# Two-layer decoder trunk on 8 cores: the opening's large transfers on one queue in order of need, a third buffer for x, and an own order of work for head 0

**Profile.** How to read it: one execution, slowest core, us unless ns; L and a number is a source line. 1 busy time by engine, 2 the same in 40 slices (tenths; PEclk the granted TensorE clock), 3 DMA queues, 4 the chain that set the end, 5 groups by cost and what they waited for, 6 DMA issues and landing times.

```text
span 1281.2 us, 29082 instructions; the slowest of 8 cores (1273.0 to 1281.2 us)
## 1 busy us (share of the span) xinstructions
PE 1158.3 (90%) x9188; PEld 654.3 (51%) x9320; DVE 837.1 (65%) x1488; ACT 726.9 (57%) x1231; POOL 665.0 (52%) x520
## 2 busy tenths in 40 slices
PE   0279999999999999999769999999999999979995
PEld 0136665666666666566535455644444444434442
DVE  0137777777777777777726666257676676775775
ACT  1255766777766677777524556366666666641222
POOL 1015767777776777777745657012222212124787
PEclk9979999999999999999979999999999999999998
DMA  8924444333342222232182662031321103020453
GB/s 179 243 70 67 68 68 67 57 52 51 50 63 34 35 34 35 35 51 34 26 169 77 183 189 99 17 67 34 57 43 35 35 2 79 6 83 32 150 158 122
DMA packets 21604, 94.66 MB, mean 74 GB/s; under 512 B 3280, under 2 KB 3536, under 8 KB 17744
## 3 DMA queue, kind: packets, MB, share of 16 engines
q0 software_dynamic: 9792, 47.32, 23.7%
q1 hardware_dynamic: 11664, 45.48, 10.7%
HBM read 123.33 MB, written 16.78 MB: 109 GB/s over the span
## 4 chain that ended last, share of the span: by engine, by line
PE 77%; DMA 8%; POOL 4%; issue 4%; DVE 3%; ACT 3%; DVEq 0%; ACTq 0%; SPq 0%; POOLq 0%
PE pair L696 11%; PE bank L723 9%; PE pair L518 9%; PE bank L764 8%; PE pair L544 8%; PE pair L505 8%; PE pair L529 8%; DMA sb_oT<-ada_w 3%; PE pair L781 3%; DMA sb_arena<-x 3%; PE pair L794 2%; PE bank L557 2%; DMA sb_arena<-hg_w_out 1%; PE bank L599 1%; PE bank L804 1%
## 5 line engine op out<-in xcount | busy, mean ns | idle before, releaser
L696 PE MATMUL pair<-sb_arena,sb_oT 128*128 128x512 bf16 x1001 | 228.4, 387 | 5.2 <-DMA sb_arena<-hg_w_out 3.7
L356 POOL TENSOR_TENSOR sb_arena<-sb_arena,sb_den 128x512 f32<-128x512 f32 x64 | 66.7, 1042 | 279.5 <-DVE sb_den L1298 279.5
L696 PEld LDWEIGHTS pair<-sb_arena,sb_oT 128*128 128x128 bf16 x1024 | 101.7, 99 | 126.6 <-issue 13.3
L201 POOL TENSOR_TENSOR sb_arena<-sb_arena 128x512 f32<-128x512 f32 x64 | 68.1, 1064 | 147.3 <-DVE sb_arena L1123 142.5
L1276 DVE TENSOR_TENSOR sb_arena<-sb_arena 128x1024 bf16<-128x1024 bf16 x124 | 91.9, 741 | 71.1 <-ACT sb_arena L1047 70.8
L1047 ACT ACTIVATE sb_arena<-pair 128x1024 bf16<-128x1024 f32 x124 | 126.5, 1020 | 20.2 <-PE pair L781 17.3
L341 POOL TENSOR_TENSOR sb_arena<-sb_arena 128x1024 f32<-128x1024 f32 x32 | 84.0, 2625 | 86.9 <-ACT sb_arena L1014 86.8
L518 PE MATMUL pair<-sb_hT,sb_arena 128*128 128x512 bf16 x497 | 122.0, 389 | 7.2 <-ACT sb_arena L873 6.4
L544 PE MATMUL pair<-sb_arena,sb_hT 128*128 128x128 bf16 x2048 | 125.0, 221 | 0.0
L529 PE MATMUL pair<-sb_hT,sb_arena 128*128 128x512 bf16 x510 | 122.0, 382 | 1.1 <-DVE sb_arena L1114 0.2
L505 PE MATMUL pair<-sb_hT,sb_arena 128*128 128x512 bf16 x480 | 116.3, 384 | 7.2 <-DVE sb_hT L1097 4.1
(11 more groups left out here) (113 smaller groups left out, 2065.9 us busy)
## 6 DMA issues: line engine op xcount, KB each, us to landing
out<-sb_arena SPq DMA_DIRECT2D x32, 512.0 KB, 2.9
sb_oT<-ada_w POOLq DMA_DIRECT2D x12, 1024.0 KB, 15.0
sb_arena<-sw_w_in POOLq DMA_DIRECT2D x9, 1024.0 KB, 9.3
sb_oT<-xT SPq DMA_DIRECT2D x4, 2048.0 KB, 16.2
sb_arena<-hg_w_fz POOLq DMA_DIRECT2D x16, 512.0 KB, 8.7
sb_arena<-hg_w_qv POOLq DMA_DIRECT2D x16, 512.0 KB, 6.1
sb_arena<-x SPq DMA_DIRECT2D x16, 512.0 KB, 7.4
sb_arena<-out SPq DMA_DIRECT2D x16, 512.0 KB, 4.6
```

The lines of the kernel that those rows point to most:

```text
L696: mm = pe.matmul(banks[(tt % 2) * 2 + nb], oT[:, e, tt * 128:(tt + 1) * 128], w[:, nb * 512:(nb + 1) * 512], start=(e == 0), stop=(e == 15))
```

**Starting point.**

| | us |
|---|---|
| median of 3 runs | 1375.56 |
| lowest, highest | 1287.11, 1411.0 |
| profiled execution | 1282.23 |
| its span, slowest core | 1281.2 |
| TensorE busy in the span | 1158.3 (90%) |
| VectorE, ScalarE, GpSimd busy | 837.1, 726.9, 665.0 |

**Reference program.**

```python
for layer in range(DEPTH):                      # 2 layers
    mod = c_act @ ada_w[layer] + ada_b[layer]   # c_act = silu(c)
    shift, scale, gate = split(mod, 3)
    h = x * (1.0 + scale) + shift
    if layer % 2 == 0: y = hgrn2_mixer(h, ...)  # q|f|i|z = h @ w_in, 16 heads of 128
    else:              y = swa_mixer(h, ...)    # window 128, 32 query heads, sinks, ALiBi
    x = layer_norm(ALPHA * x + (1.0 + gate) * y, ln_g, ln_b)

# hgrn2_mixer, per head: S_t = diag(f_t) S_{t-1} + k_t v_t^T ; o_t = S_t^T q_t
#   f = lb + (1 - lb) * sigmoid(fx) ; k = (1 - lb) * sigmoid(-fx)
#   out = (rms_norm(o) * norm_w * silu(z)) @ w_out
```

**Modification.** The four blocks of `xT` go from SyncE's queue to GpSimd's, among the weights: `ada_w` 0, 1, 2, `xT` 0, `ada_w` 3, `wFZ` 0, `xT` 1, `wQV` 0, `xT` 2, and, once TensorE has used the first two `ada_w` blocks, `xT` 3 in their place, then `wFZ` 1 and the distances. A third buffer for `xT` lies where `uu` and `rs` are later. The scan's mask and the float32 identity get semaphores of their own, so ScalarE's first wait no longer counts them; the float32 identity is loaded after `xT` 3. The periods h = -2 and -1 are replaced on every engine by a list written for head 0.

```diff
+        xTs += [f32v(61, 4096).rearrange("p (c n) -> p c n", n=512),
+                oTf[:, 0:8192].bitcast(F32).rearrange("p (c n) -> p c n", n=512)]
...
+        def pool_xT(b):
+            pool.dma_start(out=xTs[b], in_=xT_d[b].rearrange("p (c n) -> p c n", n=512)).then_inc(ld_xT[b], 16)
...
         def pool_program():
             pool.dma_start(out=ident_b[:], in_=ident_d).then_inc(ld_id, 16)
             pool.dma_start(out=tri_b[:], in_=tri_d).then_inc(ld_tri, 16)
+            pool_w_ada(ada0[0], ld_ada0[0], 0)
+            pool_w_ada(ada0[1], ld_ada0[1], 1)
+            pool_w_ada(ada0[2], ld_ada0[2], 2)
+            pool_xT(0)
+            pool_w_ada(ada0[3], ld_ada0[3], 3)
+            pool_w_FZ(0)
+            pool_xT(1)
+            pool_w_QV(0)
+            pool_xT(2)
+            pool.wait_ge(mod_half, 1)
+            pool_xT(3)
+            pool_w_FZ(1)
             pool.dma_start(out=distm[:], in_=dist_d).then_inc(ld_dist, 16)
-            for j in range(4):
-                pool_w_ada(ada0[j], ld_ada0[j], j)
-            for h in range(-2, 17):
+            pool_gd(0)
+            pool_kt(0)
+            pool_kh(0)
+            pool_gd(1)
+            pool_kt(1)
+            pool_M(0)
+            for h in range(17):
                 pool_period(h)
...
-            sp.dma_start(out=smask[:], in_=smask_d).then_inc(ld_cst, 16)
-            sp.dma_start(out=ident_f[:], in_=ident_d).then_inc(ld_cst, 16)
-            sp.dma_start(out=xTs[0], in_=xT_d[0].rearrange("p (c n) -> p c n", n=512)).then_inc(ld_xT[0], 16)
-            sp.wait_ge(ld_ada0[1], 16)
-            sp.dma_start(out=xTs[1], in_=xT_d[1].rearrange("p (c n) -> p c n", n=512)).then_inc(ld_xT[1], 16)
-            for b in range(2, 4):
-                sp.wait_ge(h0a_ok, 4 * (b - 1))
-                sp.wait_ge(h0d_ok, 4 * (b - 1))
-                sp.dma_start(out=xTs[b % 2], in_=xT_d[b].rearrange("p (c n) -> p c n", n=512)).then_inc(ld_xT[b % 2], 16)
+            sp.dma_start(out=smask[:], in_=smask_d).then_inc(ld_sm, 16)
+            sp.wait_ge(ld_xT[3], 16)
+            sp.dma_start(out=ident_f[:], in_=ident_d).then_inc(ld_idf, 16)
...
+        def pe_first():
+            pe.wait_ge(ld_FZ[0], 16)
+            pe_F(0, th_ok, 0)
+            pe_Z(0, th_ok, 0)
+            pe_V(0, th_ok, 0)
+            pe_F(1, th_ok, 0)
+            pe_Z(1, th_ok, 2)
+            pe_F(2, th_ok, 1)
+            pe_Z(2, sz_ok, 1)
+            pe_F(3, v_ok, 1)
+            pe_Z(3, sz_ok, 2)
+            pe_F(4, th_ok, 3)
+            pe_Q(0, sz_ok, 4)
+            pe.wait_ge(th_ok, 4)
...
         def act_program():
-            act.wait_ge(ld_cst, 112)
+            act.wait_ge(ld_cst, 80)
...
             act_h0(0)
+            act_tF(0)
+            act_kp(0)
             act_h0(1)
-            for h in range(-2, 17):
+            act_tZ(0)
+            act_g(0)
+            act_tF(1)
+            act_kp(1)
+            act_h0(2)
+            act_tZ(1)
+            act_E2(0)
+            act_h0(3)
+            act_E1(0)
+            act_aa(0)
+            act_tF(2)
+            act_kp(2)
+            act_tZ(2)
+            act_g(1)
+            act_tF(3)
+            act_kp(3)
+            act_tZ(3)
+            act_E2(1)
+            act_g(2)
+            act_g(3)
+            act_E1(1)
+            act_tF(4)
+            act_tZ(4)
+            for h in range(17):
                 act_period(h)
...
             dve_h0(0)
             dve_h0(1)
-            for h in range(-2, 17):
+            dve_sz(0)
+            dve.wait_ge(ld_sm, 16)
+            dve_V(0)
+            dve_scan(0)
+            dve_h0(2)
+            dve_sz(1)
+            dve_h0(3)
+            dve_sz(2)
+            dve_scan(1)
+            dve.wait_ge(ld_tri, 16)
+            dve_sz(3)
+            dve_qt(0)
+            dve_kT(0)
+            for h in range(17):
                 dve_period(h)
```

More of the change, by code:

```diff
@@ L148, in build_program @@
         ld_ada0, ld_ada1 = [sem(f"ld_ada0{i}") for i in range(4)], [sem(f"ld_ada1{i}") for i in range(4)]
-        ld_xT = [sem(f"ld_xT{i}") for i in range(2)]
+        ld_xT = [sem(f"ld_xT{i}") for i in range(4)]
+        ld_sm, ld_idf, mod_half = sem("ld_sm"), sem("ld_idf"), sem("mod_half")
         ld_FZ, ld_QV = [sem("ld_FZa"), sem("ld_FZb")], [sem("ld_QVa"), sem("ld_QVb")]
@@ L499, in pe_F @@
                 pe.wait_ge(h0d_ok, 4 * i + 4)
-                if i > 0:
-                    pe.wait_ge(th_ok, i)
             if prev_at > 0:
@@ L512, in pe_Z @@
             h, i = U // 4, U % 4
-            if h == 0 and i > 0:
-                pe.wait_ge(sz_ok, i)
             if prev_at > 0:
@@ L678, in pe_start @@
                                        cactb[:, dc:dc + 1], start=(dc == 0), stop=(dc == 7))
+                if j == 1:
+                    mm.then_inc(mod_half, 1)
             mm.then_inc(mod_ps, 1)
+        def pe_first():
[12 more added lines that the diff above has]
+            pe.wait_ge(th_ok, 4)
         def pe_out(L, tt):
@@ L827, in pe_program @@
             pe.wait_ge(set_ok, 1)
+            pe_start()
+            pe_first()
             pe.wait_ge(ld_id, 16)
-            pe_start()
-            for h in range(-2, 17):
+            for h in range(17):
                 pe_period(h)
+            pe.wait_ge(ld_idf, 16)
             for tt in range(16):
@@ L859, in act_h0 @@
         def act_h0(b):
-            act.wait_ge(ld_xT[b % 2], 16 * (b // 2 + 1))
+            act.wait_ge(ld_xT[b], 16)
             for dc in range(0, 8, 2):
-                act.activation(hT[:, dc, b * 512:(b + 1) * 512], xTs[b % 2][:, dc, :], AF.Identity,
+                act.activation(hT[:, dc, b * 512:(b + 1) * 512], xTs[b][:, dc, :], AF.Identity,
                                bias=modfm[0][:, 0, dc:dc + 1], scale=modfm[0][:, 1, dc:dc + 1]).then_inc(h0a_ok, 1)
@@ L949, in act_period @@
             base = 4 * h
-            if h == -1:
-                act_h0(2)
             act_aa(base + 1)
@@ L961, in act_period @@
             act_tZ(base + 5)
-            if h == -1:
-                act_h0(3)
             act_aa(base + 2)
@@ L1093, in dve_h0 @@
         def dve_h0(b):
-            dve.wait_ge(ld_xT[b % 2], 16 * (b // 2 + 1))
+            dve.wait_ge(ld_xT[b], 16)
             for dc in range(1, 8, 2):
-                dve.tensor_scalar(hT[:, dc, b * 512:(b + 1) * 512], xTs[b % 2][:, dc, :],
+                dve.tensor_scalar(hT[:, dc, b * 512:(b + 1) * 512], xTs[b][:, dc, :],
                                   modfm[0][:, 1, dc:dc + 1], modfm[0][:, 0, dc:dc + 1], ALU.mult, ALU.add).then_inc(h0d_ok, 1)
@@ L1200, in dve_period @@
             base = 4 * h
-            if h == -1:
-                dve_h0(2)
             dve_N(base)
@@ L1217, in dve_period @@
             dve_sz(base + 5)
-            if h == -1:
-                dve_h0(3)
             dve_V(base + 2)
@@ L1353, in dve_program @@
             dve.wait_ge(mod_ok, 2)
-            dve.wait_ge(ld_tri, 16)
             dve_h0(0)
             dve_h0(1)
-            for h in range(-2, 17):
+            dve_sz(0)
[11 more added lines that the diff above has]
+            dve_kT(0)
+            for h in range(17):
                 dve_period(h)
```

**After the run.** The edit saved 1.1% of the run time.

| | before | after |
|---|---|---|
| median, us | 1331.82 (4 runs) | 1271.24 (4 runs) |
| lowest, highest, us | 1287.11, 1411.0 | 1269.75, 1273.03 |
| profiled execution, us | 1282.23 | 1271.29 |
| mean span of the 8 cores in the profiled execution, us | 1276.9 | 1264.6 |

The ratio is 0.9891, 95% interval [0.9875, 0.9907]; two runs of before, 1375.56 and 1411.0 us, were disturbed, so the medians in the table are not to be compared, and the ratio leaves them out. A second measurement of the same changed kernel beside other runs of before gave 0.9898 [0.9877, 0.9919]. The gain is 1.0 to 1.1%, some 13 us.

What follows compares the result with a forecast made beforehand. The prediction took transfers to bound the opening until about 70 us, then the chain tanh, Ln, scan, Exp, k. From the profiled 1282.23 us it subtracted 7 for an earlier first transpose, giving 1275 us; range 1260 to 1380.

Steps and rivals of the forecast that it cites:

- The forecast of 81 us for the first transpose: Opening, head 0: the first steady step starts at about 81 us against 89.17 before.
- the Exp E1 of block 0 near 72 us: Opening, block 0: with Ln, scan and gd done by x's landing, E1 comes near 72 us, against near 87.
- a list of 9 us behind it: ScalarE before the first steady step: 12 activations of 0.6 us and some table loads of 1.3.
- the bytes stay the same: Opening transfers: the change moves no more or fewer bytes; 18.9 MB for x and two projection weights.
- GpSimd's queue carries them as fast: Opening transfers: this queue alone reads 293 GB/s, so one queue in order of need costs little.
- the feared 100 us: Opening: x at 200 GB/s on GpSimd's queue ends near 100 us, start slips about 25; slower had chance 0.07.
- the early h is not passed on whole: Opening: h of block 0 starts near 41 us instead of 49, but this 8 us gain is only partly kept.
- The first term: Opening, up to the first transpose of head 0: a gain taken as 7 us.
- The second: Everything after the first transpose of head 0: no gain counted, as the change acts on the opening alone.
- transfers bound the opening until about 70 us: Opening: transfers set the pace until about 70 us, then the chain tanh, Ln, scan, Exp, k.
- the last x block is in, near 69 us: Opening transfers: all four x blocks with two projection weights are in near 69 us, where they were before.
- The slower case: Whole kernel: x at 200 GB/s slips the start by about 25 us, giving 1305 us; slower had chance 0.07.

Runs made afterwards that it cites:

- the part-changes: Against the kernel before: order alone 0.9940, transfers alone 0.9975, gap filled 0.9986; against the changed kernel: x on SyncE's queue, 1.0010 of the time before.

**Why the prediction was too small.**

**The main cause.** Most of the gain is made before the first transpose of head 0, which opens the steady order. It starts at 89.5 us before and at 79.7 to 81.2 in three traces of the changed program (means of 8 cores): 8.3 to 9.8 of some 13 us. In the kernel before, the Ln of block 0 stood 29 us behind the projection F that it needs; in the changed kernel it follows after 9.7 us, and F itself comes 6.8 to 7.9 us earlier. Two parts make this, the lists and the transfers. With the engines' new order alone, the transfers as before, it came at 84.0 and the kernel took 0.9940 of the time before; with the new transfers alone, the order as before, at 85.4 and 0.9975. Together they give 0.989 to 0.990; the two parts (5.5 and 4.1 us) add up to 9.6 at the transpose, and in the mean span of all runs to 12.5 us (8.3 and 4.2), where both together gave 13.8.

**What was right.** The forecast of 81 us for the first transpose was met (81.2 in the first trace, 79.9 in the second), but with luck: it was added up from the Exp E1 of block 0 near 72 us and a list of 9 us behind it, and E1 came at 69.6 and the list took 11.6. That the bytes stay the same and that GpSimd's queue carries them as fast was right as well: the last block of x was in at 66.8 us (mean of 8 cores), and the feared 100 us, by which the change would have been slower, did not come. That the early h is not passed on whole was right: with the transfers alone the first F starts 7 us earlier, and the first transpose 4.1.

**The step that failed: the sum.** The prediction read 89.17 and 81 us for the first transpose, put the gain there at 7 us for a difference of 8.2, and put all that follows the transpose at nothing. The first term measured 8.3 to 9.8 us. The second is not nothing: from the first to the second transpose the changed kernel takes 8.1 to 8.3 us, against 10.2. The prediction had cited the stretch from 80 to 100 us with a granted clock of 0.83 and 15.28 us of TensorE, but gave it no term, and that stretch held a loss of its own. TensorE waits 4.3 us ahead of the first transpose, and the eight matmuls of 512 columns behind it take 3.62 us instead of 1.89, at a granted clock of 0.50, the lower of its two levels (1.2 and 2.4 GHz). That this is the clock was tried by itself: with 18 matmuls without use in the gap of the kernel before, the time between the two transposes fell from 10.2 to 8.4 us, and the kernel took 0.9986 of its time. So 1.8 us of before are shown to be the clock.

The changed kernel is not free of this loss. Its gap, of 3.0 to 3.1 us on 22 of the 24 cores in its three traces, comes ahead of the eight matmuls of Q, and the first transpose starts behind them. They take 1.89 us on three of these 22 cores and 2.5 to 3.6 on the others; as the mean of all 24 it is 2.9, so that about 1 us of the clock's loss is now paid ahead of the first transpose, where it stands within the 79.7 to 81.2.

**The account of the 13.8 us** by which the mean span of three traces of the changed program (1264.6, 1262.7 and 1262.3 us) lies below the one trace of before (1276.9): 9.2 at the first transpose, 2.3 from there to the last transpose of layer 0 (this stretch takes 558.8 us before; 556.6, 556.4 and 556.4 after), 1.9 in the output projection and normalisation of layer 0, and 0.4 elsewhere. The 1.9 are not shown to come from the change: that stage took 144.1 us in the trace of before, 142.7, 142.8 and 141.3 in the three, and 141.0 to 143.2 in the part-changes, with no order in it. So 11.5 us are found in the opening and the first steps.

**A reason that was wrong on the way.** The prediction said that transfers bound the opening until about 70 us. The order alone, with the old transfers, gave the larger part. In the kernel before, ScalarE's list had the work on the third block of x ahead of the tanh of block 1, and the Ln of block 0 far behind both: the first Ln starts 29 us after the first F. With the new list it starts 9.4 to 9.7 us after it, whatever the transfers. The trace of before could have told: the first F is at 52.87 us, the third x block is worked on at 63.16 by an engine that had idled 3.86 us for it, and the Ln of block 0, which needs no block of x but the first, comes at 81.62 (core 0). That it is ScalarE's list, and not the lists of the other engines, is read from these traces; the new lists of all engines were only tried together.

**And the order of need.** The prediction worked out when the last x block is in, near 69 us, and counted ScalarE's list on from there. The landing of that block does not set the start by itself. With the changed kernel's lists and places for x, but x on SyncE's queue beside the weights on GpSimd's, the last block was in at 66.60 us (66.37 in the changed kernel, both core 0), yet the first transpose came at 91.9 and the kernel took 1.0010 of the time before: all that the new list brings was lost. The modulation's last weights were used at 47.46 us instead of 41.13, and the first F waited 9.49 us for its weights. The Trainium skill, page "DMA: Bandwidth & Descriptors", section "Queues, rings and completion order", says that each DMA engine takes turns between the queues that have work, packet by packet; this trace agrees in what it shows, since with two queues the modulation's weights, needed first, came 6.3 us later while the last block of x was in within 0.3 us of the same time. The third buffer, on the other hand, brings no gain that is seen: without it the kernel took 0.9904 of the time, with it 0.9898 in the same measurement.

**The range.** Its upper end, 1380 us, was set by the spread of the measured runs, not by the change. The slower case that it named, a start 25 us later, is put at 1305 us; 25 us more than 1282.23 are 1307. The four runs after lie between 1269.75 and 1273.03 us; a range worked out from the opening would have been enough.

**What stays open.** The mean span of all runs fell by 13.8 us (1276.0 to 1262.2) in the second measurement, and by 13.2 without the third buffer; where the 2 us beyond the 11.5 of the opening and the first steps are made is not known. The traces cannot tell, as the opening varies by over 1 us from trace to trace and the output stage by 3 us. By the slowest core, which sets the time, the gain is known less well, as the cores of a trace lie 7 to 14 us apart. What the separate semaphores of the constants bring, as a part of the new transfers, was not tried.

**What to carry to other kernels.**

At the start of a kernel, look for the engine whose fixed list holds work that needs a late transfer ahead of work that does not need it, and reorder the list; then give the transfers that list's order, on one queue. Neither part alone gave more than 0.6%, together they gave 1.0 to 1.1%, and the new list with transfers in the wrong order gave nothing. Where a row of the profile shows a lowered clock behind a gap, give it a term in the sum: here eight matmuls behind the gap took 3.62 us instead of 1.89. Filling the gap with matmuls whose result is not used brought 1.8 us back. Look also at where the gap goes: in the changed kernel it stands ahead of other matmuls on the same path, and about 1 us of the loss is paid there.

**What the runs showed of the hardware.**

GpSimd's queue alone moved x (float32 in and out) at 309 to 342 GB/s in slices of 3.5 us, and the weights, which are read as float32 and written as half the bytes, mostly at 138 to 186 GB/s written (core 5 of the changed kernel). A queue of its own for x did not bring x in sooner: the last block was in at 66.60 us, against 66.37 on one queue (core 0).

Gaps of nearly the same length did not always cost TensorE its clock. Behind 3.11 us without work the eight matmuls of Q took 1.89 us on core 0 of the changed kernel, at a granted clock of 1.00; behind 3.12 us they took 3.56 us on core 5, at 0.52.

A change of ScalarE's function table cost little more than the load itself. In the changed kernel, core 0:

```profile
72.93 0.72 ACT L931 ACTIVATE sb_arena<-sb_arena,sb_lbm 128x512 f32<-128x512 f32 x1
...
73.67 1.28 ACT L907 ACT_TABLE_LOAD   x1
...
74.96 0.60 ACT L907 ACTIVATE sb_arena<-pair 128x512 f32<-128x512 f32 x1
```

The Ln ends at 73.65, the tanh behind the load starts at 74.96: 1.31 us for the change. That is also the least and the median of all 536 changes in this trace, 8 cores. The Trainium skill, page "ScalarE: Activation LUTs", section "What ACT_TABLE_LOAD costs", gives about 1283 ns for the load and about 2.66 us for the whole switch with a drain; the load agrees with 1.28 here, the whole does not, and the measurement decides.
